# Two attention units moved into the last query projection, and the cache copies moved to ScalarE's queue in the convolution stage

## The chip, the cores and the metric

The kernel runs on one core of a Trainium2 chip. The core has TensorE (PE in the profile; its weight loads are PEld), VectorE (DVE), ScalarE (ACT), GpSimd (POOL) and SyncE (SP), each with its own queue of instructions, and sixteen DMA engines that serve the DMA queues of SyncE, ScalarE and GpSimd. The metric is the device time of one execution in microseconds (us).

## The reference

One decoder layer on a prompt of 1024 positions and on 8 sample sequences of 8 new positions each, all in float32. The sample group has key and value caches of three window sizes.

```python
z = jnp.einsum('nsd,de->nse', x, w_in)            # q | k | v | conv x_in, B, C | gate_a, gate_c
q = rope(q.reshape(n, s, N_GROUPS, N_SLOTS, HEAD_DIM), pos)
k = rope(k.reshape(n, s, N_GROUPS, N_SLOTS, HEAD_DIM), pos)
...
for gi, (win, dil) in enumerate(DIL_GROUPS):      # (128, 1), (512, 4), (2048, 16)
    o, lse = dilated_band_attention(q[:, :, gi], k[:, :, gi], v[:, :, gi], dil, win // dil)
y_att = combine_groups(outs, lses, xp.dtype)
z_conv = short_conv(u_ext, conv_w[layer])         # u = c_c * c_in
...
k_all = jnp.concatenate([buf[:, :, 0], k[:, :, gi]], axis=1)
v_all = jnp.concatenate([buf[:, :, 1], v[:, :, gi]], axis=1)
kv_s[gi].append(jnp.stack([k_all[:, n_all - n_prev:], v_all[:, n_all - n_prev:]], axis=2))
```

The last lines are what the cache copies are for: the sample caches are returned shifted by the 8 new rows, so of each sequence all old rows but the first 8 (120, 504 and 1016 rows of 4 KB, for 8 sequences: 52 MB) are copied from input to output in HBM. Behind these stages the layer goes on with the branch products, a layer norm, expert retrieval (PEER) and a second layer norm.

## The kernel before

The program is a row of stages, each a block of five instruction lists, one per engine, which meet at its end: load_x, prompt_attn, sample_attn, conv_gates, branches, and the later ones, which the change does not touch. Engines wait for each other by semaphores; the order on each engine is the one written down.

prompt_attn handles the 8 head slots in four pairs, s = 0 to 3. For each s it makes three projections, ri = 0 (values), 1 (keys), 2 (queries), each over NT = 9 tiles of rows (8 of the prompt, tile 8 with the 64 sample rows). For a tile TensorE runs 24 matmuls of 384 columns (project, lines 59 to 61: each float32 product is split in three), into one of three banks of PSUM, tile number modulo 3. VectorE rotates the tile out of the bank (rotate, L374 to L380) and frees it (z_free). TensorE turns the rotated tile (turn, L469), ScalarE copies it into kT or qT (copy_turn, L298 and L300).

Then come NU = 32 attention units: 16 natural ones (a query tile of one head, group 0), and 16 of residue classes (groups 1 and 2). A unit u goes through scores (TensorE, L483, into bank u modulo 3 of the same three), mask_scores (VectorE, L389), exp (ScalarE, L308), turn_probs (TensorE, L493), copy_probs (ScalarE, L316), weigh_values (TensorE, L506) and keep_out (VectorE, L396). TensorE issues scores two units ahead.

The weights of a projection, 1.5 MB, come in eight DMAs of SyncE (load, L223) into w_raw; ScalarE and VectorE split them into two parts (split_w, L289 and L359). The values' weights of the next s are loaded by SyncE after the keys of this s have been written to the outputs (keep_rows, L231 and L233), and split at u = 8, between ScalarE's copy_probs of unit 8 and its exp of unit 10. GpSimd's list in this stage (L272 to L282) waits until all weights of an s are split, issues cache copies (two in s = 0, one each in s = 1 and 2), then waits for attS and writes it to HBM.

conv_gates makes five projections for each of 8 column blocks, 40 units. A unit needs its own weights, c_raw, 512 KB in lines of 512 bytes, loaded by SyncE two units ahead (L856), split by ScalarE (L882) and VectorE (L912), and has 72 matmuls of TensorE. The stage begins with two small loads (cs_rows, L851 and L852), which TensorE turns and ScalarE copies to cs (L877). The copies' semaphore, cache_moved, is waited for only at the very end of the program.

The order of ScalarE's list in copy_turn and exp, of VectorE's in rotate and mask_scores, and of TensorE's in project, turn and scores is what the change edits.

Of the kernel before, what the change touches and what calls it, by code (L numbers as in the profile page):

```python
# [18 lines left out]
KD = D // P  # L19
# [97 lines left out]
def prompt_attn(nc, io, k):  # L117
# [17 lines left out]
    SR = 3  # L135
# [20 lines left out]
    with ExitStack() as c:  # L156
# [115 lines left out]
        @block.gpsimd  # L272
        def _(pool):
            for s in range(SP):
                pool.wait_ge(w_lo_done, s * 6 + 6)
                for g, a, b in ((0, 0, 120), (1, 0, 504)) if s == 0 else ((2, (s - 1) * 508, s * 508),) if s < 3 else ():
                    pool.dma_start(io[f"o_kv{g}_sample"][0, :, a:b].rearrange("b r w s2 e -> b (r w s2 e)"),
                                   io[("cache_kv_w128", "cache_kv_w512", "cache_kv_w2048")[g]][0, :, DS + a:DS + b]
                                   .rearrange("b r w s2 e -> b (r w s2 e)")).then_inc(k["cache_moved"], 16)
                pool.wait_ge(at_done, 2 * (s + 1))  # L280
                pool.dma_start(io["s_att"][s][:, :SEQ], attS[:]).then_inc(att_out, 16)  # L281
            pool.wait_ge(att_out, 16 * SP)  # L282

        @block.scalar
        def _(act):
# [44 lines left out]
            for s in range(SP):  # L330
                if s >= 1:
                    weigh_groups(s - 1)
                    turned_out(s - 1)
                    act.wait_ge(att_out, 16 * s)
                split_w(s, 1)
                act.wait_ge(z_ready, z_of(s, 0, NT - 1) + 1)
                split_w(s, 2)
                for ri in (1, 2):
                    for t in range(PT):
                        copy_turn(s, ri, t)  # L340
                exp(s, 0)
                for u in range(NU):
                    if u + 1 < NU:
                        exp(s, u + 1)
                    copy_probs(s, u)
                    if u == 8 and s + 1 < SP:
                        split_w(s + 1, 0)
# [4 lines left out]
        def _(dve):  # L352
# [68 lines left out]
            for s in range(SP):  # L421
                if s >= 1:
                    dve.wait_ge(kv_out, NKV * s)
                    dve.wait_ge(v_out, 16 * s)
                for t in range(NT):
                    keep(s, t)
                    if t == 2:
                        if s >= 1:
                            combine(s - 1)
                    if t == NT - 3:  # L430
                        split_w(s, 1)
                for ri in (1, 2):
                    for t in range(NT):
                        if t < 2:
                            dve.drain()
                        rotate(s, ri, t)
                        if t == 2 and ri == 1:
                            split_w(s, 2)
                mask_scores(s, 0)
                mask_scores(s, 1)  # L440
                for u in range(NU):
                    if u + 2 < NU:
                        mask_scores(s, u + 2)
                    if u >= 1:
                        keep_out(s, u - 1)
                    if u == 8 and s + 1 < SP:
                        split_w(s + 1, 0)
                keep_out(s, NU - 1)
# [1 line left out]

        @block.tensor
        def _(pe):
            def project(s, ri, t):
                n, zi = rows_of(t), z_of(s, ri, t)
                if zi >= 3:
                    pe.wait_ge(z_free, zi - 2)
                for kk in range(KD):
                    m = split3(pe, ps[:n, zi % 3, :W3], k["xTh"][:, kk, t * P:t * P + n], k["xTl"][:, kk, t * P:t * P + n],
                               parts(ri)[:, 0, kk], parts(ri)[:, 1, kk], kk == 0, kk == KD - 1)
                m.then_inc(z_ready, 1)  # L460

            def turn(s, ri, t):
                at = (s * 2 + ri - 1) * PT + t
# [8 lines left out]
            def scores(s, u):  # L472
                kind, where, h = units[u]
                if u >= SR:
                    pe.wait_ge(s_free, s * NU + u - SR + 1)
                q = where if kind == "N" else r_tile(where)
                need = where if kind == "N" else PT - 1 if where[1] else PT // 2 - 1
                pe.wait_ge(turn_free, (s * 2 + 1) * PT + need + 1)
# [43 lines left out]
            for s in range(SP):  # L522
                if s >= 1:
                    pe.wait_ge(s_free, s * NU)
                for ri in range(3):
                    pe.wait_ge(w_lo_done, (s * 3 + ri) * 2 + 2)
                    for t in range(NT):
                        project(s, ri, t)
                        if ri == 0 and t == 5 and s >= 1:
                            join(s - 1)  # L530
                        if ri == 1 and t == 0 and s >= 1:
                            pe.wait_ge(at_done, 2 * s)
                        if ri >= 1 and t >= 1:
                            turn(s, ri, t - 1)
                pe.wait_ge(z_free, z_of(s, 2, NT - 1) + 1)
                scores(s, 0)
                scores(s, 1)
                for u in range(NU):
                    if u + 2 < NU:
                        scores(s, u + 2)  # L540
                    if units[u][0] == "R" and units[u - 1][0] == "N":
# [272 lines left out]
def conv_gates(nc, io, k):  # L814
# [5 lines left out]
    with ExitStack() as c:  # L820
# [51 lines left out]

        @block.scalar
        def _(act):
            act.sem_inc(z_act, AJ)
            act.wait_ge(cs_ready, 1)
            act.activation(cs[:], ps[:, 7, :KD * CS].rearrange("p (j s) -> p j s", j=KD), ACT.Copy).then_inc(cs_done, 1)  # L877
# [1403 lines left out]
```

## Time and profile before

| | us |
|---|---|
| median of 3 runs | 4880.58 (4880.19 to 4886.71) |
| profiled execution | 4848.39 |
| its span | 4846.9 |
| load_x | 0 to 44 |
| prompt_attn | 44 to 930 |
| sample_attn | 940 to 1196 |
| conv_gates, its 40 units | 1197 to 1704, from 1205.9 |
| the later stages | 1704 to 4847 |

Over the span TensorE's matmuls are busy 83% of the time, VectorE 63%, GpSimd 36%, ScalarE 25%. The profile's chain that ended last holds only about 3% of the span, so it says nothing of the stages in question. The rows further down are read so: a time is counted from the span's start; the number in square brackets is the idle time of the engine just before, with what ended it; PEclk is the share of TensorE's full clock of 2.4 GHz that was granted, and of its two levels 0.5 means 1.2 GHz.

### The profile page before, as it was taken

The page shows a single profiled execution, that of the slowest core. Times are in us where ns is not written, and L with a number is a line of the kernel's source. Part 1 is how long each engine was busy: PE and PEld are TensorE (multiplying, and loading weights), DVE is VectorE, ACT ScalarE, POOL GpSimd, SP SyncE. Part 2 cuts the span into 40 slices and gives each one's busy share as a digit, 9 for nine tenths or more (in the row PEclk, how much of TensorE's full clock was granted, in tenths as well). Part 3 has the DMA queues.
Part 4 walks back from the last instruction along what each step waited for, and adds up shares of the span by engine and source line. Part 5 has one row for each costly group of instructions (what it writes and reads, how often), then busy time and mean ns, then how long its engine had stood idle before and what let it go on. Part 6 is the DMA issues. An engine that isn't in the chain of part 4 may idle for free. (4 is left out here: it accounts for less than half of the span.)

```text
span 4846.9 us, 65426 instructions
## 1 busy us (share of the span) xinstructions
PE 4006.1 (83%) x25177; PEld 3718.5 (77%) x25177; DVE 3065.5 (63%) x5902; ACT 1201.3 (25%) x2161; POOL 1762.2 (36%) x1228
## 2 busy tenths in 40 slices
PE   7898979798999988798247488888888889888883
PEld 7796969565999987587246478888888888888882
DVE  3332323321222233389989689989999999999984
ACT  1212121311111111133269212222222222222220
POOL 0000000000000001457610567766666666666644
PEclk9686969898999999888679799999999999999996
DMA  5433322362111144210014899999999999999973
GB/s 156 147 103 116 116 102 64 84 188 79 54 57 62 53 143 143 77 31 18 1 70 191 316 356 359 357 352 352 357 356 360 352 360 357 358 355 357 357 280 113
DMA packets 481064, 982.56 MB, mean 203 GB/s; under 512 B 50173, under 2 KB 264573, under 8 KB 478818
## 3 DMA queue, kind: packets, MB, share of 16 engines
q0 software_dynamic: 156704, 619.52, 34.2%
q1 hardware_dynamic: 322946, 355.12, 22.2%
q10 hardware_dynamic: 1152, 4.46, 0.2%
q8 instruction: 162, 2.65, 0.2%
q14 instruction: 100, 0.82, 0.1%
HBM read 901.43 MB, written 131.28 MB: 213 GB/s over the span
## 5 line engine op out<-in xcount | busy, mean ns | idle before, releaser
L1907 POOL DMA_INDIRECT u_row<-in_peer_u_dram,eid x512 | 789.3, 1542 | 697.0 <-DVE dots L1966 402.3
L59 PE MATMUL e_ps<-coef_h,v_h 128*128 128x288 f32 x2048 | 659.1, 322 | 248.3 <-DVE v_l L1935 203.0
L59 PE MATMUL e_ps<-hBh,u_h 128*128 128x288 f32 x2048 | 607.2, 296 | 61.3 <-DVE u_l L1928 36.3
L1982 DVE SCALAR_TENSOR_TENSOR f_row<-v_row,g_coef,f_row 128x1024 f32<-128x1024 f32 x508 | 651.7, 1283 | 4.2 <-DMA v_row<-in_peer_v_dram,eid 3.7
L59 PEld LDWEIGHTS e_ps<-coef_h,v_h 128*128 128x128 f32 x2048 | 412.9, 202 | 303.1 <-DVE v_l L1935 248.5
L1913 POOL DMA_INDIRECT v_row<-in_peer_v_dram,eid x512 | 572.1, 1117 | 197.0 <-issue 154.3
L60 PE MATMUL e_ps<-coef_l,v_h 128*128 128x288 f32 x2048 | 632.5, 309 | 0.0
L61 PE MATMUL e_ps<-coef_h,v_l 128*128 128x288 f32 x2048 | 630.5, 308 | 0.0
L1966 DVE CUSTOM_DVE_ANT_0 u_row<-u_row,h_row 128x1024 f32<-128x1024 f32 x512 | 621.7, 1215 | 9.5 <-DMA u_row<-in_peer_u_dram,eid 9.4
L61 PE MATMUL e_ps<-hBh,u_l 128*128 128x288 f32 x2048 | 606.9, 296 | 0.0
L60 PE MATMUL e_ps<-hBl,u_h 128*128 128x288 f32 x2048 | 606.7, 296 | 0.0
L59 PEld LDWEIGHTS e_ps<-hBh,u_h 128*128 128x128 f32 x2048 | 387.6, 189 | 62.1 <-DVE u_l L1928 37.0
L60 PEld LDWEIGHTS e_ps<-coef_l,v_h 128*128 128x128 f32 x2048 | 413.4, 202 | 0.0
L61 PEld LDWEIGHTS e_ps<-coef_h,v_l 128*128 128x128 f32 x2048 | 412.3, 201 | 0.0
L60 PEld LDWEIGHTS e_ps<-hBl,u_h 128*128 128x128 f32 x2048 | 387.6, 189 | 0.0
L61 PEld LDWEIGHTS e_ps<-hBh,u_l 128*128 128x128 f32 x2048 | 387.3, 189 | 0.0
L59 PE MATMUL c_ps<-xTh,c_wh 128*128 128x384 f32 (+1 forms) x960 | 317.5, 331 | 18.4 <-DVE c_wl L912 18.4
L60 PE MATMUL c_ps<-xTl,c_wh 128*128 128x384 f32 (+1 forms) x960 | 316.9, 330 | 0.0
L61 PE MATMUL c_ps<-xTh,c_wl 128*128 128x384 f32 (+1 forms) x960 | 316.8, 330 | 0.0
L1867 ACT ACTIVATE v_h<-v_raw 128x512 fp32r<-128x512 f32 x256 | 160.4, 627 | 620.2 <-PE e_ps L61 599.8
L868 POOL DMA_DIRECT2D s_gate<-gate x16 | 8.5, 531 | 760.7 <-ACT gate L899 760.7
L281 POOL DMA_DIRECT2D s_att<-attS x4 | 2.3, 570 | 765.0 <-ACT attS L327 765.0
(287 smaller groups left out, 8591.9 us busy)
## 6 DMA issues: line engine op xcount, KB each, us to landing
u_raw<-in_peer_uT_dram SPq DMA_DIRECT2D x128, 512.0 KB
v_raw<-in_peer_vQ_dram SPq DMA_DIRECT2D x256, 256.0 KB
s_g<-gate_block SPq DMA_DIRECT2D x9, 4096.0 KB, 11.2
x_gate<-s_g SPq DMA_DIRECT2D x64, 576.0 KB
out_o_kv_sample_dram<-in_cache_kv_w_dram POOLq DMA_DIRECT2D x2, 16256.0 KB, 93.7
cache<-in_cache_kv_w_dram SPq DMA_DIRECT2D x80, 256.0 KB
c_raw<-in_w_in_dram SPq DMA_DIRECT2D x40, 512.0 KB
w_raw<-in_w_in_dram SPq DMA_DIRECT2D x96, 192.0 KB, 3.8
```

The costliest lines, as they stand in the source:

```text
L59: pe.matmul(out, lh, rh, start=first, stop=False)
L60: pe.matmul(out, lh, rl, start=False, stop=False)
L61: return pe.matmul(out, ll, rh, start=False, stop=last)
L281: pool.dma_start(io["s_att"][s][:, :SEQ], attS[:]).then_inc(att_out, 16)
L868: pool.dma_start(io["s_gate"][x][j], gate[:, x]).then_inc(gate_out[x], 16)
L1867: act.activation(vh[:, n % 2], vraw[:, n % VR], ACT.Copy).then_inc(v_hi, 1)
L1907: pool.indirect_dma_start(urow[:, r % RING], None, io["peer_u"][0], bass.IndirectOffsetOnAxis(ap=eid[:, r:r + 1], axis=0)).then_inc(urow_i ...
L1913: pool.indirect_dma_start(vrow[:, r % RING], None, io["peer_v"][0], bass.IndirectOffsetOnAxis(ap=eid[:, r:r + 1], axis=0)).then_inc(vrow_i ...
L1966: dve.tensor_tensor_reduce(urow[:, r % RING], urow[:, r % RING], hrow[:, t % 2], 1.0, 0.0, ALU.mult, ALU.add, dots[:, s % 2, x:x + 1]).the ...
L1982: dve.scalar_tensor_tensor(out=f, in0=vrow[:, r % RING], scalar=coef[:, s % 2, x:x + 1], in1=f, op0=ALU.mult, op1=ALU.add).then_inc(weighe ...
```

## The change

In prompt_attn TensorE's projection can be issued in halves. The units 0 and 1 of each s start earlier: their scores stand before and in the middle of tile 8's query projection, their masks before VectorE's rotation of tile 8, their exponentials before ScalarE's last copy of the turned queries. The scores of units 0, 1 and 2 now wait for the banks of tiles 6, 7 and 8 one by one instead of for the last alone. The four cache copies leave GpSimd's list in prompt_attn and become the first instructions of ScalarE's list in conv_gates.

```diff
@@ prompt_attn, gpsimd
             for s in range(SP):
-                pool.wait_ge(w_lo_done, s * 6 + 6)
-                for g, a, b in ((0, 0, 120), (1, 0, 504)) if s == 0 else ((2, (s - 1) * 508, s * 508),) if s < 3 else ():
-                    pool.dma_start(io[f"o_kv{g}_sample"][0, :, a:b].rearrange("b r w s2 e -> b (r w s2 e)"),
-                                   io[("cache_kv_w128", "cache_kv_w512", "cache_kv_w2048")[g]][0, :, DS + a:DS + b]
-                                   .rearrange("b r w s2 e -> b (r w s2 e)")).then_inc(k["cache_moved"], 16)
                 pool.wait_ge(at_done, 2 * (s + 1))
@@ prompt_attn, scalar
                     for t in range(PT):
+                        if ri == 2 and t == PT - 1:
+                            exp(s, 0)
+                            exp(s, 1)
                         copy_turn(s, ri, t)
-                exp(s, 0)
-                for u in range(NU):
+                copy_probs(s, 0)
+                copy_probs(s, 1)
+                exp(s, 2)
+                for u in range(2, NU):
@@ prompt_attn, vector
+                        if ri == 2 and t == PT:
+                            mask_scores(s, 0)
+                            mask_scores(s, 1)
                         rotate(s, ri, t)
...
-                mask_scores(s, 0)
-                mask_scores(s, 1)
@@ prompt_attn, tensor
-            def project(s, ri, t):
+            def project(s, ri, t, rows=range(KD)):
...
-                for kk in range(KD):
+                for kk in rows:
...
-                m.then_inc(z_ready, 1)
+                if rows[-1] == KD - 1:
+                    m.then_inc(z_ready, 1)
@@ scores
                 if u >= SR:
                     pe.wait_ge(s_free, s * NU + u - SR + 1)
+                else:
+                    pe.wait_ge(z_free, z_of(s, 2, NT - SR + u) + 1)
@@ the list
-                    for t in range(NT):
+                    for t in range(NT if ri < 2 else PT):
...
-                pe.wait_ge(z_free, z_of(s, 2, NT - 1) + 1)
                 scores(s, 0)
+                project(s, 2, PT, range(KD // 2))
                 scores(s, 1)
-                for u in range(NU):
+                project(s, 2, PT, range(KD // 2, KD))
+                turn(s, 2, PT - 1)
+                turn_probs(s, 0)
+                turn_probs(s, 1)
+                weigh_values(s, 0)
+                scores(s, 2)
+                scores(s, 3)
+                for u in range(2, NU):
@@ conv_gates, scalar
+            for g, a, b in ((0, 0, 120), (1, 0, 504), (2, 0, 508), (2, 508, 1016)):
+                act.dma_start(io[f"o_kv{g}_sample"][0, :, a:b].rearrange("b r w s2 e -> b (r w s2 e)"),
+                              io[("cache_kv_w128", "cache_kv_w512", "cache_kv_w2048")[g]][0, :, DS + a:DS + b]
+                              .rearrange("b r w s2 e -> b (r w s2 e)")).then_inc(k["cache_moved"], 16)
             act.sem_inc(z_act, AJ)
```

What stands on TensorE between the last query projection and the third unit, before:

```order
L61 MATMUL a_ps<-w_parts,xTl 64x384
L469 MATMUL a_ps<-ident,qR 128x128 x3
L483 MATMUL a_ps<-kT,qT 128x128 x2
L483 MATMUL a_ps<-kT,qT 128x256
L493 MATMUL a_ps<-ident,S 128x128
L483 MATMUL a_ps<-kT,qT 128x256
L493 MATMUL a_ps<-ident,S 128x128
L506 MATMUL a_ps<-vR,PTs 128x64
```

and after (line numbers of the changed file: 471 is turn, 487 scores, 497 turn_probs, 510 weigh_values), from the middle of tile 8 on:

```order
L61 MATMUL a_ps<-w_parts,xTl 64x384
L487 MATMUL a_ps<-kT,qT 128x128
L59 MATMUL a_ps<-w_parts,xTh 64x384
...
L61 MATMUL a_ps<-w_parts,xTl 64x384
L471 MATMUL a_ps<-ident,qR 128x128 x3
L497 MATMUL a_ps<-ident,S 128x128 x2
L510 MATMUL a_ps<-vR,PTs 128x64
L487 MATMUL a_ps<-kT,qT 128x256 x3
```

The scores of unit 1 stand inside the projection and the scores of units 2, 3 and 4 in a row behind the first product with the values.

ScalarE's list at the start of conv_gates, before:

```order
L556 UNCONDITIONAL_BRANCH
L873 UNCONDITIONAL_BRANCH
L877 ACTIVATE cs<-c_ps 128x152
L878 UNCONDITIONAL_BRANCH
L878 ISA
```

and after:

```order
L884 UNCONDITIONAL_BRANCH
L887 DMA out_o_kv_sample_dram<-in_cache_kv_w_dram 8x8x15360
L887 DMA out_o_kv_sample_dram<-in_cache_kv_w_dram 8x32x16128
L887 DMA out_o_kv_sample_dram<-in_cache_kv_w_dram 8x32x16256 x2
L892 ACTIVATE cs<-c_ps 128x152
```

The four copies stand ahead of the copy to cs and of every split of c_raw; their pattern, 8 sequences outermost, is the one that GpSimd's had.

## Rows read from the trace of the kernel before

**Rows 1.** The page's granted TensorE clock in 40 slices, tenths of full.

```profile
PEclk9686969898999999888679799999999999999996
```

**Rows 2.** By stretch: busy us of PE, PEld, DVE, ACT, POOL, then PEclk, DMA share, GB/s.

```profile
165.00:190.00 25.00, 23.83 (x76) 15.68 (x76) 7.10 (x33) 8.29 (x31) 0.00 (x0) 0.55 0.51 218
396.00:420.00 24.00, 22.71 (x76) 15.35 (x76) 7.36 (x34) 8.61 (x31) 0.00 (x0) 0.57 0.49 196
630.00:645.00 15.00, 13.81 (x76) 9.30 (x76) 6.90 (x33) 8.14 (x30) 0.00 (x0) 1.00 0.51 202
862.00:877.00 15.00, 14.09 (x80) 9.65 (x80) 7.88 (x37) 9.58 (x35) 0.00 (x0) 1.00 0.08 21
...
669.00:739.00 70.00, 69.85 (x256) 57.20 (x257) 17.65 (x67) 22.43 (x67) 0.00 (x0) 0.50 0.05 6
877.00:915.00 38.00, 37.45 (x253) 30.98 (x252) 15.71 (x63) 21.76 (x62) 0.00 (x0) 1.00 0.04 2
```

**Rows 3.** Timeline of PE: the three long waits in prompt attention (start, us, engine, line).

```profile
202.31 0.69 PE L493 MATMUL a_ps<-ident,S 128*128 128x128 f32 x2 [12.45 <-ACT S L308]
...
437.09 0.69 PE L493 MATMUL a_ps<-ident,S 128*128 128x128 f32 x2 [16.68 <-ACT S L308]
...
669.15 0.69 PE L493 MATMUL a_ps<-ident,S 128*128 128x128 f32 x2 [24.52 <-ACT S L308]
```

**Rows 4.** Timeline of ACT around the wait of s = 2.

```profile
642.26 0.38 ACT L316 ACTIVATE PTs<-a_ps 128x256 f32<-128x256 f32 x1 [0.52 <-PE a_ps L493]
664.70 1.48 ACT L289 ACTIVATE w_parts<-w_raw 128x1536 fp32r<-128x1536 f32 x1 [22.05 <-DMA w_raw<-in_w_in_dram]
667.12 1.48 ACT L289 ACTIVATE w_parts<-w_raw 128x1536 fp32r<-128x1536 f32 x1 [0.94 <-DMA w_raw<-in_w_in_dram]
668.51 0.49 ACT L308 ACTIVATE S<-S,stat 128x256 f32<-128x256 f32 x1
```

**Rows 5.** Timeline of SyncE's queue: the issue of w_raw, s = 0 and s = 2.

```profile
131.38 65.24 SPq L223 DMA_DIRECT2D w_raw<-in_w_in_dram  x8
...
594.10 69.38 SPq L223 DMA_DIRECT2D w_raw<-in_w_in_dram  x8
```

**Rows 6.** The cache copies among the DMA issues: count, KB each, median us to landing.

```profile
out_o_kv_sample_dram<-in_cache_kv_w_dram POOLq DMA_DIRECT2D x2, 16256.0 KB, 93.7
...
out_o_kv_sample_dram<-in_cache_kv_w_dram POOLq DMA_DIRECT2D x1, 16128.0 KB, 90.6
...
out_o_kv_sample_dram<-in_cache_kv_w_dram POOLq DMA_DIRECT2D x1, 3840.0 KB, 28.5
```

**Rows 7.** DMA queues from 140 to 180 us: packets, MB, share of 16 engines.

```profile
q0 software_dynamic: 134, 8.64, 49.9%
q1 hardware_dynamic: 134, 0.06, 0.5%
```

**Rows 8.** The same from 2499 to 2512 us, where SyncE writes one s_g block.

```profile
q1 hardware_dynamic: 144, 4.19, 75.3%
```

**Rows 9.** Timeline of PE where the projection ends and the units begin, s = 1.

```profile
396.81 0.92 PE L483 MATMUL a_ps<-kT,qT 64*128 64x128 f32 x6 [0.84 <-DVE qR L376]
398.21 0.33 PE L493 MATMUL a_ps<-ident,S 128*128 128x128 f32 x1 [0.48 <-ACT S L308]
```

**Rows 10.** Timeline of SyncE's queue, VectorE and PE where the convolution stage begins.

```profile
1196.96 0.36 SPq L851 DMA_DIRECT2D cs_rows<-in_state_conv_dram  x1
...
1198.08 61.46 SPq L856 DMA_DIRECT2D c_raw<-in_w_in_dram  x8
...
1206.06 1.23 DVE L912 TENSOR_TENSOR c_wl<-c_raw,c_wh 128x1024 fp32r<-128x1024 f32 x1 [0.29 <-ACT c_wh L882]
...
1205.90 0.68 PE L59 MATMUL c_ps<-xTh,c_wh 128*128 128x384 f32 x1 [5.60 <-DVE c_wl L912]
...
1220.58 0.34 PE L59 MATMUL c_ps<-xTh,c_wh 128*128 128x384 f32 x1
```

## The prediction

> **What bounds the kernel now.** The stretches to read are prompt attention (45 to 915 us, four head-slot pairs s = 0 to 3, which I call slots) and the start of the convolution stage (from 1197 us); nothing after that is edited. The chain that ended last names only the tail of the program, so I read the stretches themselves, in the order of the groups.
>
> The page's row of the granted clock [rows 1] dips in slices 2, 4 and 6 (counted from 1) and stays at 9 later. The table by stretches [rows 2] says what the dips are. Each slot ends with 32 attention units. Up to the place where ScalarE splits weights (behind unit 8) TensorE has the same 76 matmul records in slots 0, 1 and 2: they take 25 and 24 us in slots 0 and 1 at a mean clock of 0.55 and 0.57, and 15 us in slot 2 at 1.00. The other units take 70 us at 0.50 (slot 2; slots 0 and 1 read alike) and 38 us at 1.00 in slot 3. So half clock (1.2 instead of 2.4 GHz) costs 10 us before the split and 32 us behind it. TensorE is busy nearly throughout, so in attention it is the bound at half clock; it stands still only at one place in slots 0, 1 and 2, before the turn of unit 10, for 12.45, 16.68 and 24.52 us, 53.65 in all [rows 3].
>
> ScalarE holds it there. In slot 2 it copies unit 8's probabilities until 642.64, then waits 22.05 and 0.94 us for w_raw, splits the next slot's value weights in two pieces of 1.48 us, and goes on at 668.51 [rows 4]. The loads are late because SyncE's issue of them stands for 65 us in slot 0 and 69 in slot 2 (slot 1's queue stands for 65 us as well) [rows 5]. These stands are the cache copies': 52 MB in four issues that land 28.5, 90.6 (behind the first) and 93.7 us after their issue [rows 6]. In 40 us of the first pair the copy's queue moved 134 pieces of 8.64 MB, that is 64 KB each, and SyncE's queue also 134 pieces, of 512 bytes each, at a DMA share of 50% [rows 7]. Piece for piece, then, on the engines that the copy uses, half of the sixteen: SyncE gets 134 / 40 = 3.35 of its small pieces a microsecond there while a copy lasts.
>
> **The copies leave prompt attention.** GpSimd loses four issues; it only waits there for attS, so that is worth nothing itself. The loads land some 50 us before unit 8 and no longer wait. What stays of the stall is ScalarE's two splits, 2 x 1.48 = 2.96 us. In slot 2 ScalarE was away from its chain for 668.51 - 642.64 = 25.87 us and TensorE idle for 24.52 [rows 3, 4], so 1.35 us is absorbed and 1.6 us of idle stays. Gain: 53.65 - 3 x 1.6 = 48.8 us.
>
> **The first two units move into the last projection.** TensorE does the score of unit 0 before tile 8's projection, of unit 1 in its middle, and turns the last q tile after it; VectorE masks before it rotates tile 8; ScalarE takes both exponentials before its last copy of q. No matmul is added. Before, TensorE idled 0.84 us for the rotation and 0.48 us for the exponential [rows 9], so at most 1.3 us a slot is to be had. Behind the new order stands a wait of its own: the copy of unit 0's probabilities queues on ScalarE behind the last q copy, and unit 0's product with the values waits for it. Bounds 0 and 1.3 us, I take 0.7, for four slots 2.8 us. The new waits on z_free for units 0 to 2 ask for rotations of tiles 6, 7 and 8; the first is a tile old, the second ends during the half projection, so I cost them at nothing; if the second were late it would cost some tenths of a microsecond.
>
> What that idle does to the clock weighs more. [...] The edit halves it, so I count the clock as kept up to unit 8 in slots 0 and 1: 10 + 9 = 19 us. At unit 8 the split then idles TensorE for 1.6 us, more than the gap that twice lowered the clock. I take it that it falls there in slots 0, 1 and 2, and the later units stay at 70 us as now. Slot 3 has no split and stays. Attention in all: 48.8 + 19 + 2.8 = 71 us less.
>
> **The copies enter the convolution stage.** ScalarE issues all four as its first instructions, at about 1197.3, beside SyncE's rows at 1196.96 and ahead of the first c_raw load at 1198.08 [rows 10]. In one queue they last 0.7 + 90.6 + 93.7 + 93.7 = 279 us by [rows 6], a few less since landing latencies overlap: 275 to 279, until about 1474. ScalarE's issues themselves I bound by nothing and by the stand of SyncE's queue [rows 5]; they need not matter, as the work behind them waits for c_raw anyway. A c_raw load is 512 KB in lines of 512 bytes, 1024 pieces, half of them on the engines that copy: 512 / 3.35 = 153 us. Now two such loads land before 1206. With the copies the first lands near 1352, and unit 0 runs under their cover; the second would need 306 us, so it lands when the copies end, near 1474. Split by ScalarE (about 1.06 us) and VectorE (1.23) follow, and unit 1 of 40 starts near 1477 instead of 1220.58 [rows 10]. Everything behind it shifts: +257 us. Nothing covers it: the 40 units are TensorE's dense work and each needs its own load. Below: if one or two loads slip through before the first big piece, one or two units more are done under cover, 12 us each (233). Above: if ScalarE's queue stands too, unit 0 isn't covered, 14.7 us more (272).
>
> No DMA that ScalarE issues before has large pieces, so whether a hardware queue hands over 64 KB whole rests on the nearest row: SyncE's queue, of the same kind, moved 4.19 MB in 144 entries, 16 of them mere completions, that is 32 KB apiece and uncut [rows 8]. I take them as whole.
>
> The Trainium skill (DMA: Bandwidth & Descriptors, SWDGE vs HWDGE vs iDMA) puts the boundary at which a DMA engine changes queues at preferably 4096 bytes. The trace disagrees where it can be read, with 134 pieces against 134. By that rule a small line would wait for a sixteenth of such a piece and the loads would be hidden; that is the fourth rival.
>
> **Sum.** 4848.4 (profiled execution; the span is 1.5 us less) - 71 + 257 = 5034. The median of the runs, 4880.6, lies 32 us above the profiled one; the same difference on it gives **5066 us**.
>
> **Rivals.**
> 1. The clock is lost early. If the halved gap still lowers it, 19 us come back, and in slot 3, whose timing the edit moves and which held it by the same luck, 10 + 32 = 42 us are lost: up to 5066 + 61 = 5127. For it: two of four gaps did so. Chance 0.2.
> 2. The clock survives the split. Then 32 us less in each slot where it does: 5034, 5002 or 4970. For it: the gap of slots 2 and 3 was survived at 1.3 us; against: 1.6 us is longer and stands in one piece. Chance 0.2.
> 3. ScalarE's queue spreads each copy over all sixteen engines. They would take half the time, some 138 us, and the stage loses 120 instead of 257: 4930. Against: the outermost count of the copies' pattern is 8 and isn't changed, and under it the DMA share was 50%. Chance 0.05. The Trainium skill (same page, Why a DMA increments its semaphore by 16) states that the number of engines divides that outermost count, which would make it eight on this queue as well; the share of 50% agrees for GpSimd's.
> 4. The other side: the hardware queue breaks the copies into pieces so small that a c_raw load still takes less than a unit's 12 us. The point of decision is one foreign piece per line: 64 lines an engine, so pieces under 12 / 64 = 0.19 us instead of the 2.4 us that 64 KB take (8 engines x 40 us / 134). Then the stage loses some 3 us: 4880.6 - 71 + 3 = 4812, and 4717 with the clock held throughout. Against it: [rows 7, 8]. Chance 0.1.
> That the edit doesn't do what it says (the loads in attention still late) would leave 49 us there and end near 5115; since no copy is queued before 1197, I hold it for part of the first rival's range.
>
> **How the numbers follow.** Forecast 0.45 (5042 to 5085 by the bounds of its terms), rivals 0.2, 0.2, 0.05, 0.1. Range 4965 to 5115: it takes in the second rival whole and most of the first, and leaves out the third, the fourth and the end of the first. A measurement of this kernel tells about 0.2%, 10 us, from no change. Faster is the fourth rival alone and a little of the third with the clock held: 0.11; within 0.2%: 0.02; slower: 0.87.
>
> **What would show it.** In prompt attention SyncE's queue rows of 65 and 69 us are gone and the w_raw waits of ScalarE with them; the TensorE idle at unit 8 is 1 to 2 us in slots 0 to 2; the mean clock is 1.00 over the first 15 us of each slot and 0.50 behind the split. In the convolution stage ScalarE waits twice for c_raw, some 150 us from 1200 on and some 105 us behind unit 0, TensorE with it, and a DMA share of 50% for 275 us; from unit 1 on the units follow at 12 us as before. If instead ScalarE's waits for c_raw are a few microseconds, my piece-for-piece reading doesn't carry over to this queue, and the time comes out below 4880.

## Result, and the profile after

The changed kernel takes 5045.03 us in the median of five runs (5029.95 to 5080.43), the kernel before 4880.58 (4843.87 to 4887.6) in the five beside it: ratio 1.0364, 95% interval 1.0317 to 1.0412. It is slower, by 164 us in the medians, whose ratio is 1.0337. One run of this document, late16_split's of 4831.73 us, took 2.4% more than the fastest of its kernel, and the ratios leave it out. The profiled execution of after took 5080.43 us and is the slowest of its five, the one of before (4848.39) is near its fastest, so the traces differ by 232 us; where the other 68 us lie is part of what follows.

The page of after: the clock in 40 slices (tenths of full), and under it the busy share of the DMA engines.

```profile
PEclk9696877896579999988858969999999999999996
DMA  3020210643531113421002499999999999999983
```

**Prompt attention.** By stretch, after (busy us of PE, PEld, DVE, ACT, POOL, then PEclk, DMA share, GB/s): the start of the units in s = 0 and s = 3, and the rest of s = 3.

```profile
165.00:190.00 25.00, 23.68 (x88) 16.64 (x87) 11.88 (x41) 13.32 (x40) 0.00 (x0) 0.61 0.05 12
...
811.00:836.00 25.00, 24.13 (x86) 16.70 (x86) 8.06 (x37) 10.05 (x36) 0.00 (x0) 0.60 0.05 12
...
836.00:900.00 64.00, 64.00 (x238) 52.78 (x237) 14.40 (x56) 19.84 (x56) 0.00 (x0) 0.50 0.03 2
```

The clock falls within 6 us behind the last projection in all four slots, in slot 3 too, which held it in [rows 2]. The DMA share is 0.05 where it was 0.51. The idle that was to be halved, PE at the start of the units of s = 0:

```profile
165.91 0.43 PE L510 MATMUL a_ps<-vR,PTs 128*128 128x64 f32 x2 [0.59 <-ACT PTs L311]
...
168.12 0.44 PE L497 MATMUL a_ps<-ident,S 128*128 128x128 f32 x2 [0.72 <-ACT S L303]
```

It is 0.59 + 0.72 = 1.31 us, against 0.84 + 0.48 = 1.32 in [rows 9]. Before, TensorE waited for the rotation and for the first exponential; now it waits for ScalarE's copy of the first probabilities and for the exponential of unit 2. The idle moved and kept its size. The loads are in time, as forecast: SyncE's queue issues w_raw in 4.46 us instead of 65 [rows 5], and ScalarE splits without a wait.

```profile
128.68 4.46 SPq L223 DMA_DIRECT2D w_raw<-in_w_in_dram  x8
```

```profile
181.74 2.85 ACT L284 ACTIVATE w_parts<-w_raw 128x1536 fp32r<-128x1536 f32 x2
```

At half clock, as here, TensorE doesn't stand at the split at all; the long waits of [rows 3] have no successor.

**The convolution stage.** ScalarE, SyncE's queue and PE where it begins, after:

```profile
1179.08 16.85 ACTq L887 DMA_DIRECT2D out_o_kv_sample_dram<-in_cache_kv_w_dram  x4
1196.06 0.30 ACT L892 ACTIVATE cs<-c_ps 128x152 f32<-128x152 f32 x1 [33.69 <-issue]
1346.98 1.28 ACT L897 ACT_TABLE_LOAD   x1 [150.62 <-DMA c_raw<-in_w_in_dram]
...
1447.37 1.06 ACT L897 ACTIVATE c_wh<-c_raw 128x1024 fp32r<-128x1024 f32 x1 [98.03 <-DMA c_raw<-in_w_in_dram]
```

```profile
1180.19 290.49 SPq L867 DMA_DIRECT2D c_raw<-in_w_in_dram  x6
```

```profile
1350.72 0.68 PE L59 MATMUL c_ps<-xTh,c_wh 128*128 128x384 f32 x1 [168.46 <-DVE c_wl L927]
```

```profile
1449.81 0.68 PE L59 MATMUL c_ps<-xTh,c_wh 128*128 128x384 f32 x1 [84.99 <-DVE c_wl L927]
```

ScalarE waits for c_raw twice, 151 and 98 us; the two loads land 166 and 266 us after their issue at 1180 and 1181. Unit 1 begins 549.3 us behind the last attention unit (900.5, the end of the last weigh_values) where before it was 1220.58 - 914.5 = 306.1: 243 us. The queues from 1200 to 1240 us, packets, MB, share:

```profile
q10 hardware_dynamic: 144, 8.77, 50.6%
q1 hardware_dynamic: 144, 0.07, 0.6%
```

144 pieces of 61 KB in the mean on ScalarE's queue against 144 lines of 512 bytes on SyncE's: one for one, on half of the engines, as in [rows 7]. The 4096 bytes of the Trainium skill (DMA: Bandwidth & Descriptors, SWDGE vs HWDGE vs iDMA) don't show here on a hardware queue either.

### The profile page after: what moved, and what is told of

Its sections match the earlier page's. It is cut to its first block and busy times, and to the rows that moved or that the text cites. A ratio compares the mean times of both kernels' runs of the same rounds, so it can differ in the third digit from the quotient of the medians.

```text
span 5078.9 us, 65433 instructions
## 1 busy us (share of the span) xinstructions
PE 4050.7 (80%) x25177; PEld 3755.6 (74%) x25177; DVE 3063.0 (60%) x5902; ACT 1200.5 (24%) x2161; POOL 1753.7 (35%) x1224
## 3 DMA queue, kind: packets, MB, share of 16 engines
q8 instruction: 162, 2.65, 0.2%
## 5 line engine op out<-in xcount | busy, mean ns | idle before, releaser
L59 PEld LDWEIGHTS c_ps<-xTh,c_wh 128*128 128x128 f32 x960 | 183.9, 192 | 267.4 <-issue 182.2
L927 DVE TENSOR_TENSOR c_wl<-c_raw,c_wh 128x1024 fp32r<-128x1024 f32 x40 | 48.7, 1225 | 504.1 <-ACT c_wh L897 501.5
```

The costliest lines, as they stand in the source:

```text
L59: pe.matmul(out, lh, rh, start=first, stop=False)
L927: dve.tensor_tensor(wl[:, i % 2], raw[:, i % 2], wh[:, i % 2].bitcast(F32), ALU.subtract).then_inc(w_lo, 1)
```

## The experiments

All kernels are read in the same way. "Attention" is the sum over the four slots from the first turn_probs to the end of the last weigh_values, from the profiled execution; "rest" is that execution's time less this sum. Without the stalls at unit 8 a slot takes some 52 us at full clock, 83 to 85 if the clock falls at the split, and 88 to 92 if it falls within 6 us of the start. The experiments ran in three lots, each beside before on the same chip, whose medians there were 4844.47 (the first four), 4870.33 (conv_) and 4868.18 us (late16); ratios are against before in the same lot, and times of different lots are compared by their traces. Each rest is read from one execution: those of the three kernels with after's copies (after, copies_only, clock_fill) differ by up to 15 us, so that much of a rest is noise.

| kernel | median (runs) | profiled | slots | attention | rest |
|---|---|---|---|---|---|
| before | 4880.58 (4843.87 to 4887.6) | 4848.39 | 104.8, 108.3, 106.9, 50.6 | 370.6 | 4477.8 |
| after | 5045.03 (5029.95 to 5080.43) | 5080.43 | 90.3, 90.3, 90.3, 90.4 | 361.2 | 4719.2 |
| before_again | 4874.3 | 4874.3 | 104.0, 101.9, 104.4, 92.0 | 402.3 | 4472.0 |
| attn_only | 4844.98 (4827.87 to 4883.06) | 4879.33 | 104.6, 106.5, 106.7, 90.3 | 408.1 | 4471.2 |
| copies_only | 5082.72 (5080.65 to 5084.37) | 5084.19 | 91.8, 91.6, 83.7, 91.6 | 358.7 | 4725.5 |
| clock_fill | 5021.43 (5016.02 to 5028.85) | 5016.02 | 85.3, 82.7, 85.3, 52.2 | 305.5 | 4710.5 |
| conv_pool64 | 5010.46 (4984.91 to 5036.02) | 4984.91 | 89.1, 85.0, 84.9, 51.9 | 310.8 | 4674.1 |
| conv_pool4k | 4920.78 (4898.09 to 4943.47) | 4898.09 | 92.3, 85.0, 84.9, 51.9 | 314.0 | 4584.1 |
| conv_act4k | 4992.76 (4990.2 to 4995.31) | 4995.31 | 89.1, 85.0, 85.0, 51.9 | 310.9 | 4684.4 |
| conv_act16 | 4962.71 (4938.32 to 4987.1) | 4987.1 | 87.5, 91.9, 90.4, 90.4 | 360.2 | 4626.9 |
| late16 | 4781.57 (4771.55 to 4835.25) | 4771.55 | 85.0, 84.9, 85.0, 51.9 | 306.7 | 4464.9 |
| late16_fill | 4780.25 (4778.81 to 4783.36) | 4778.81 | 83.7, 85.3, 85.3, 52.2 | 306.4 | 4472.4 |
| late16_split | 4751.27 (4719.51 to 4751.36, and 4831.73) | 4751.36 | 51.9, 51.9, 89.1, 91.9 | 284.7 | 4466.7 |
| late16_fill_split | 4679.25 (4673.26 to 4686.8) | 4673.35 | 52.2, 52.2, 52.2, 52.2 | 208.8 | 4464.6 |

### A second trace of before

> The kernel before once more, for a second trace. Its runs lie in two clusters, 4844 to 4848 and 4880 to 4888 us. Theory: the clusters are whether TensorE keeps its full clock in the attention units of one slot (32 to 42 us a slot). Then a profiled run near 4880 shows one slot more at half clock than the first trace (slot 3, or slot 2 before unit 8), one near 4848 shows the same as the first. Rival: the 37 us lie elsewhere (a DMA wait in a later stage), and the attention units read as in the first trace at either time.

It took 4874.3 us. The beginning and the rest of slot 3:

```profile
851.00:866.00 15.00, 14.84 (x46) 9.84 (x46) 4.09 (x20) 6.37 (x25) 0.00 (x0) 0.53 0.08 20
880.00:942.00 62.00, 62.00 (x229) 50.91 (x229) 13.98 (x54) 19.28 (x55) 0.00 (x0) 0.50 0.03 2
```

Slot 3 is at half clock here and took 92.0 us, 41 more than the 50.6 of the first trace; the rests of the two traces agree within 6 us. The other slots changed too: slot 1, which had lost the clock at its start, holds it here up to the stall (101.9 us against 108.3), and slot 2 loses it 2.5 us behind its start. The same program holds or loses the clock from run to run. The median of before is then probably that of a kernel with slot 3 at half clock: 4880.58 - 4477.8 gives 403 us of attention, near this trace's 402, and the trace that I predicted from had 371. Only two of before's runs have a trace.

### The two parts of the change apart

attn_only has the new order, and GpSimd's copies where they were in before. copies_only has the old order and

```diff
@@ prompt_attn, gpsimd
-                    pool.dma_start(io[f"o_kv{g}_sample"]... .then_inc(k["cache_moved"], 16)
@@ conv_gates, scalar
+            for g, a, b in ((0, 0, 120), (1, 0, 504), (2, 0, 508), (2, 508, 1016)):
+                act.dma_start(io[f"o_kv{g}_sample"]... .then_inc(k["cache_moved"], 16)
```

> The new attention order, with the copies on GpSimd in prompt attention as before. Theory: the order of the first two units is worth nothing by itself (idle of 1.3 us a slot before and after) and the clock is lost in every slot some 6 us behind the first unit; the three stalls at unit 8 (12 to 25 us) stay: between 0 and +30 us against the kernel before, 4880 to 4910, all four slots at half clock. Rival (the prediction's step): the halved idle keeps the clock up to unit 8 in slots 0 and 1, 22 us less, near 4860.

> The old attention order, with the four copies on ScalarE's queue at the start of the convolution stage. Theory: the whole loss lies in the copies. The convolution stage is about 248 us longer, up to its unit 1, and the three stalls in prompt attention (54 us) are gone: 4881 + 248 - 36 to 54, or 5075 to 5093 if nothing else changes, 5045 if the clock does as in the changed kernel. Rival: part of the loss comes from the new order of the first units; then it is clearly below 5045, near 5020.

attn_only against before: 0.9981 (0.9941 to 1.0022) over ten and thirteen runs, both spread over some 55 us: the new order alone is worth nothing that shows, the lower end of what I expected. I was wrong that every slot loses the clock at the start: slots 0 and 2 held it for 16.5 and 15.3 us, up to the stall. Its idle at the start of the units, in slot 1, which lost it, is again 0.59 + 0.73 us:

```profile
395.44 0.43 PE L515 MATMUL a_ps<-vR,PTs 128*128 128x64 f32 x2 [0.59 <-ACT PTs L316]
...
397.67 0.44 PE L502 MATMUL a_ps<-ident,S 128*128 128x128 f32 x2 [0.73 <-ACT S L308]
```

copies_only against before: 1.0459 (1.0403 to 1.0515), a median inside the 5075 to 5093 us that I expected. Its rest is 4725.5, that of after 4719.2: the loss sits in the copies' new place. With the old order and no copies in prompt attention the clock was lost early in three slots of four. Over all traces without filling matmuls (the next section) the clock outlived the start in 4 of 12 slots in the old order and in 17 of 32 in the new one. Whether the new order makes the loss rarer I can't say from that: one trace of the new order holds all four slots (late16), two hold none (after, conv_act16).

### Filling the idle

clock_fill is after with matmuls into free banks, whose results are overwritten:

```diff
+            def fill(bank, n):
+                for _ in range(n):
+                    pe.matmul(ps[:, bank, :W3], k["xTh"][:, 0, :P], k["xTh"][:, 0, :W3], start=True, stop=True)
...
                 turn_probs(s, 1)
+                fill(7, 3)
                 weigh_values(s, 0)
                 scores(s, 2)
                 scores(s, 3)
+                fill(3, 4)
```

> The changed kernel with seven matmuls of 128x384 (fp32r) more in each slot, in the two places where TensorE idles between the last projection and unit 2: three before the first product with the values, four before the turn of unit 2. Their results are overwritten. They take as long as the idle, about 1.2 us. Theory A: the idle of 1.3 us is what lowers the clock. Then it stays full at least to the split at unit 8 (10 us less a slot, 5045 - 40 = 5005), and, if the split of 3 us doesn't lower it, throughout (42 us less a slot, 5045 - 168 = 4877). Theory B: the units themselves, small turns and products with gaps between them, don't hold the clock, idle or not: the clock falls a few us behind the last projection all the same, 5045 within 10.

Three stretches: the start and the rest of s = 0, and the whole of s = 3.

```profile
166.00:177.00 11.00, 10.94 (x61) 7.33 (x60) 5.67 (x25) 6.72 (x25) 0.00 (x0) 1.00 0.10 27
181.00:250.00 69.00, 68.94 (x253) 56.20 (x253) 17.63 (x66) 22.38 (x66) 0.00 (x0) 0.50 0.04 4
...
792.00:842.00 50.00, 50.00 (x322) 39.77 (x322) 21.83 (x91) 29.84 (x90) 0.00 (x0) 1.00 0.06 8
```

The clock now holds over the start in all four slots, and in slot 3 to its end. In slots 0 to 2 it falls at the split, 16 to 18 us behind the start, beside this idle of PE at unit 10 (s = 0):

```profile
181.06 0.69 PE L497 MATMUL a_ps<-ident,S 128*128 128x128 f32 x2 [1.30 <-ACT S L303]
```

So theory A holds up to the split, and the split is a second cause, which late16_split tests below. The gain over after is 64 us between the profiled executions, 56 of them in attention. In the runs it isn't clear of noise: 1.0339 (1.0283 to 1.0396) against 1.0364 (1.0317 to 1.0412), on different chips. Some of after's runs, it seems, had the clock over the start without the filling, as conv_pool64's trace of the same attention code has in three slots.

### Queue, size of the pieces, number of engines

Four kernels move the same bytes at the start of the convolution stage. conv_pool64 issues after's four copies from GpSimd. The 4 KB kernels issue each copy as two, of every second row (and wait for eight at the end):

```diff
+                for h in range(2):
+                    pool.dma_start(io[f"o_kv{g}_sample"][0, :, a + h:b:2].rearrange("b r w s2 e -> b r (w s2 e)"), ...
```

conv_act16 turns the pattern, 32 chunks outermost:

```diff
-                act.dma_start(... .rearrange("b r w s2 e -> b (r w s2 e)"),
+                act.dma_start(... .rearrange("b r w s2 e -> b (r w s2 e)").rearrange("b (c n) -> c b n", c=32),
```

> The changed kernel with the same four copies, in the same 64 KB pieces, issued by GpSimd instead of ScalarE at the start of the convolution stage. Theory: the loss is piece for piece arbitration between 64 KB pieces and 512-byte lines, whatever queue has the pieces: the wait for the first c_raw stays near 150 us, unit 1 starts as late as with ScalarE (within 10 us), the time within 15 us of the changed kernel. Rival: ScalarE's queue is what makes it (its 13.9 us issue, a hardware queue beside a hardware queue): then the waits are clearly shorter.

> As conv_pool64, but each copy as two DMAs of every second row, so that its pieces are rows of 4 KB; the bytes, the queue and the eight engines are the same. Theory: a small line waits for one foreign piece, now a sixteenth as long (2.4 us / 16 = 0.15 us); the first c_raw lands after some 64 x 0.17 = 11 us instead of 153, the copies still run for about 280 us or a little more beside the 40 units, and the stage is 5 to 40 us longer than without copies: some 4820 to 4860. Rival: the engines' bytes are what counts (each queue gets its share by bytes or the copy goes first): the delay stays near 250 us.

> The same 4 KB pieces, issued by ScalarE. [...] Delay 200 to 270 us as with 64 KB. Rival: the issue doesn't stand, the delay is that of conv_pool4k (5 to 40 us).

> The changed kernel with the copies' pattern turned, 32 chunks outermost and the 8 sequences inside, same 64 KB pieces (30 KB for the smallest), on ScalarE's queue. Theory: the outermost count of 8 is what kept the copies on eight of the sixteen engines. With 32 they use sixteen, last 138 to 145 us, and every line of c_raw meets them: the first load would need 2 x 153 us, so both loads land when the copies end; unit 1 starts 120 to 140 us late instead of 248: near 4930. Rival: the number of engines doesn't come from the outermost count: the share stays 50% and the time that of the changed kernel.

I read the delays from the rests, against the 4467 us that the four late16 kernels, which have no copies in that stage, average: after +252, conv_pool64 +207, conv_act4k +217, conv_act16 +160, conv_pool4k +117. The runs, two of each, are too few to rank the four: against before conv_pool64 is 1.0302 (1.014 to 1.0465), conv_act4k 1.0266 (1.0161 to 1.0371), conv_act16 1.0204 (1.0046 to 1.0362), conv_pool4k 1.0118 (0.9967 to 1.0269).

conv_pool64, queues from 1160 to 1200 us:

```profile
q0 software_dynamic: 165, 10.69, 102.4%
q1 hardware_dynamic: 165, 0.08, 0.7%
```

Still one for one, but GpSimd's queue kept all sixteen engines busy, two copies side by side, where ScalarE's kept eight. So the copies end sooner (the last piece at 1361, 231 us behind the first, against 266 in after). I had expected a first wait near 150 us and no difference between the queues within 10 us. The first wait was 119 us, with two more, of 39 and 68, behind it, and the difference in the rests is 45 us; the one for one is the same, the number of engines is not.

conv_act16, queues from 1200 to 1240 us, and ScalarE's first split:

```profile
q10 hardware_dynamic: 206, 12.91, 97.1%
q1 hardware_dynamic: 205, 0.10, 1.2%
```

```profile
1342.68 1.28 ACT L897 ACT_TABLE_LOAD   x1 [163.49 <-DMA c_raw<-in_w_in_dram]
```

On ScalarE's queue the outermost count decides the number of engines, as the Trainium skill has it (DMA: Bandwidth & Descriptors, Why a DMA increments its semaphore by 16). Both loads of c_raw land when the copies end, at 1342. But twice the engines aren't twice the rate: 12.91 MB in 40 us against 8.77, a piece takes 3.1 us (median) instead of 2.4. The wait is 164 us and not the 138 to 145 that I expected.

conv_pool4k, ScalarE and GpSimd:

```profile
1152.90 1.28 ACT L898 ACT_TABLE_LOAD   x1 [15.46 <-DMA c_raw<-in_w_in_dram]
...
1258.74 1.28 ACT L915 ACT_TABLE_LOAD   x1 [45.28 <-POOLq L880]
```

```profile
1257.62 4.74 POOL L877 DMA_DIRECT2D out_o_kv_sample_dram<-in_cache_kv_w_dram  x3 [116.82 <-issue]
```

With 4 KB pieces the first load is waited for 15 us instead of conv_pool64's 119, on the same queue and with the same bytes. The cleanest pair is conv_act4k and after, on ScalarE's queue and eight engines both; the median time from issue to landing of the first two loads of c_raw, conv_act4k first:

```profile
c_raw<-in_w_in_dram SPq DMA_DIRECT2D x2, 512.0 KB, 21.8
...
c_raw<-in_w_in_dram SPq DMA_DIRECT2D x2, 512.0 KB, 216.4
```

The first of them landed after 16 us against 166. The size of the foreign piece is the cause of the stall. What remains in conv_pool4k, 117 us against the 5 to 40 that I expected, has other causes: GpSimd stands 117 us between its issues and frees the gate buffers late (L880), PE idles 36.6 us at unit 5 for it, and another 41 at unit 10, before which ScalarE waited 49.55 us for the gate writes that queue behind the copies. Those two are 73 us more than before's waits at these units. Most of the rest is loads that still come late: PE waits 14 us more at unit 0 and 20 in all at units 3 to 9.

conv_act4k shows the same standing on ScalarE:

```profile
1128.51 216.68 ACTq L888 DMA_DIRECT2D out_o_kv_sample_dram<-in_cache_kv_w_dram  x8
```

The 13120 pieces, 1640 for each of eight engines, hold up the issuing engine for 217 us and the splits with it, and the delay is inside the 200 to 270 us expected, though the loads were there. After's 104 pieces for each engine held it for 17 us.

### Copies where no DMA is wanted, and a clock that holds

late16 is after without copies in the convolution stage, and with

```diff
@@ retrieve, sync, behind the loop that loads q_raw
+            for g, a, b in ((0, 0, 120), (1, 0, 504), (2, 0, 508), (2, 508, 1016)):
+                sp.dma_start(... .rearrange("b (c n) -> c b n", c=32), ...
```

The _split kernels cut the split at unit 8 in pieces of half the size, one in every second unit:

```diff
@@ prompt_attn, scalar
-                    if u == 8 and s + 1 < SP:
-                        split_w(s + 1, 0)
+                    if u in (8, 10, 12, 14) and s + 1 < SP:
+                        split_piece(s + 1, u // 2 - 4)
@@ prompt_attn, vector
-                    if u == 8 and s + 1 < SP:
-                        split_w(s + 1, 0)
+                    if u in (11, 13, 15, 17) and s + 1 < SP:
+                        split_piece(s + 1, (u - 11) // 2)
```

> The changed kernel's attention, with the copies taken out of the convolution stage and issued by SyncE in the retrieval stage, behind its last load of q_raw (2252 us in the kernel before, after which its DMA share was 0.00 until the stage's end near 2478), in the turned pattern of conv_act16 (32 chunks outermost). Theory: nothing else needs a DMA there; the convolution stage is as without copies, 247 us shorter than the changed kernel's, and the copies last 165 us and are hidden: near 4798 (4775 to 4815). Rival: something in that stage reads or writes HBM after all, or the next stage's first loads queue behind them: some tens of us more there, 4820 to 4860.

> late16 with the seven filling matmuls of clock_fill in each slot. Theory: the 24 us that clock_fill gained on the changed kernel add up with it: 5021 - 247 = 4774, 24 below late16, the clock falling only at the split in slots 0 to 2. Rival: without the copies the split is ready earlier or later and falls elsewhere; then the two don't add up.

> late16 without filling matmuls, but with the split of the next values' weights at unit 8 (ScalarE 2.85 us, VectorE 3.43 us in one go) cut in four pieces a side, one every second unit (ScalarE at units 8 to 14, VectorE at 11 to 17). Theory: the split's idle (1.3 us at full clock) only matters where the clock got as far as unit 8 at its full level; in most slots it is lost before, in the idle between the projection and unit 2. So little is gained: 0 to 30 us below late16. Rival: the transition's idle is lost or kept by chance and the split decides; then 40 us or more.

> Both: the filling matmuls and the split in pieces. Theory: these are the two idles that lower the clock in the attention units, and without them it stays full in all four slots, as it did in slot 3 of clock_fill (66 us against 84 to 87 in slots 0 to 2): some 59 us below late16_fill, near 4715. Rival: the turns and small products don't hold the clock for 60 us once a piece of the split or anything else opens a smaller gap: the clock falls somewhere behind unit 8, 4740 to 4775.

Against before, on one chip: late16 0.987 (0.980 to 0.994), late16_fill 0.9833 (0.9775 to 0.989), late16_split 0.9738 (0.9663 to 0.9813), late16_fill_split 0.9624 (0.9581 to 0.9667). Only the last is faster by more than 2% with its whole interval. In late16 the copies are issued at 2175 and done at 2342 us, at the full rate of sixteen engines (first row), and the rest of the program doesn't feel them: 4465 us. The row of [rows 10]'s stage, PE's first unit, is back at a wait of 5.68 us (second).

```profile
2185.00:2342.00 157.00, 66.46 (x376) 60.72 (x375) 139.78 (x811) 51.00 (x53) 104.29 (x37) 0.67 0.98 326
```

```profile
1131.93 0.68 PE L59 MATMUL c_ps<-xTh,c_wh 128*128 128x384 f32 x1 [5.68 <-DVE c_wl L923]
```

late16's median is where I expected it (4775 to 4815). late16_split tells most of the clock. Its slots 0 and 1 are at full clock throughout, slots 2 and 3 lose it at the start. The idle of PE, first in slot 0, then in slot 2:

```profile
165.21 0.43 PE L527 MATMUL a_ps<-vR,PTs 128*128 128x64 f32 x2 [0.59 <-ACT PTs L319]
...
167.43 0.44 PE L514 MATMUL a_ps<-ident,S 128*128 128x128 f32 x2 [0.73 <-ACT S L311]
...
514.52 0.43 PE L527 MATMUL a_ps<-vR,PTs 128*128 128x64 f32 x2 [0.59 <-ACT PTs L319]
...
516.74 0.44 PE L514 MATMUL a_ps<-ident,S 128*128 128x128 f32 x2 [0.73 <-ACT S L311]
```

```profile
168.00:190.00 22.00, 22.00 (x138) 16.74 (x138) 13.14 (x51) 16.48 (x53) 0.00 (x0) 1.00 0.08 10
...
518.00:540.00 22.00, 22.00 (x72) 15.62 (x72) 5.98 (x28) 9.38 (x30) 0.00 (x0) 0.50 0.01 3
```

The same idle to the hundredth, once with the clock kept and once lost. An idle of 1.3 us is a gamble in this place; what decides it in a given slot I haven't settled. The split in one piece was none: in all 16 slots, over seven traces, that reached it at full clock and without a stall of loads, the clock fell there. With the split in pieces the slots that reached it so, 0 and 1 here and 0 to 2 of late16_fill_split, kept the clock to their end, so the split's idle is shown as the second cause. With the filling as well, the gamble is gone, in this trace and by the spread of the runs; three of late16_fill_split's four slots (of the fourth the same):

```profile
340.00:391.00 51.00, 50.94 (x327) 40.17 (x326) 25.67 (x98) 32.96 (x97) 0.00 (x0) 1.00 0.06 8
515.00:566.00 51.00, 50.94 (x328) 40.21 (x326) 25.64 (x97) 32.93 (x97) 0.00 (x0) 1.00 0.06 8
690.00:741.00 51.00, 50.94 (x327) 40.24 (x326) 22.65 (x93) 30.18 (x93) 0.00 (x0) 1.00 0.06 8
```

Its six runs lie within 14 us. Of late16_split's four, three lie within 32 us and the fourth 80 us above them. The filling alone brings no better median (4780.25 against 4781.57, not the 24 us expected) but a spread of 5 us instead of 64; late16's profiled run had all four starts at full clock without it. The pieces alone bring 30 us, at the edge of the 0 to 30 expected and not clear of noise, and keep the gamble; together they bring 102. My 4715 for the last was too high because I took slot 3 of clock_fill at 66 us, with some projection in it; a slot is 52, three slots save 98.

## Why the prediction was right or wrong

The forecast of 5066 us stands 21 above the median and inside its range. It is right in its sign and in the cause of the loss, the copies' new place, which copies_only shows alone. That the sum came so near is in part luck: of its two terms the copies' is sound, and the attention's is nearly right in the median for a reason that is half not mine.

- **The copies in the convolution stage** (+257, bounds 233 to 272): 243 us up to unit 1, 241 in the rests of the two traces, 252 against the kernels without copies. Right in mechanism too: eight engines, one for one, two waits for c_raw with unit 0 between them, 151 and 98 us against "some 150" and "some 105"; from its issue the first load took 166 us, not 153. The term is 5 to 16 us too large, since the copies last 266 us and not 275 to 279. The first two, for which I had 91.3 us from [rows 6], take 97: their 28.5 and 90.6 overlapped before, when both ran side by side. The two of 93.7 take 169 together and not 187; the median of their pieces is 2.40 us in after and was 2.65 to 2.70 in before.
- **The issues of ScalarE** "may stand": 16.85 us for the four, under the wait for c_raw, free as said.
- **The stalls at unit 8** (-48.8): gone, in all three slots. Where the clock is full at the split an idle of 1.30 us stays (clock_fill, late16), against my 1.6; where it is at half none does.
- **"The edit halves it, so I count the clock as kept up to unit 8."** This is the step that failed. The idle is 1.31 us before and after; I had looked at the waits that the edit takes away and not worked out those that its own order makes, although I had named one of them, the product of unit 0 behind the last q copy. The 2.8 us of the shorter transition aren't there either. The size of this step was off as well: the 10 and 9 us a slot were read in the old order, and in the new one a slot that loses the clock at its start takes 90.3 us and one that keeps it to the split 85.0, so the 19 us would have been about 11 even with the clock kept.
- **"Slot 3 has no split and stays."** It didn't in after's trace nor in before's second. It holds in some runs and not in others, as the first rival says. In the profiled execution that rival is the whole of the attention: all four slots lose the clock at the start, 361 us against my 370.6 - 71 = 300.
- **"It falls there in slots 0, 1 and 2", at the split.** Right, where the clock gets as far: 83 to 85 us a slot in clock_fill and late16, and 85 in slots 1 and 2 of conv_pool64, which runs after's attention code as it is and shows the forecast's pattern but for slot 0 (310.8 us in all).
- **The median.** I added the 32 us between profile and median as a constant. By before's second trace they are slot 3 at half clock (41 us, less 9 in slots 1 and 2), and four of the five runs of before lie in the upper cluster. After's four other runs, which have no trace, imply, by their times less its rest of 4719.2, attention of 311 to 328 us; the median's is 326. So against a median of before with 403 the attention is 77 us shorter and the rest 241 longer, 164 in all, near my -71 and +257. Two errors cancel, and that is luck: the gain that I gave to the edit's shorter idle comes in part from slot 3, which before's median seems to lose and some of after's runs to hold. That last step is inferred from times alone.
- **The other rivals.** Sixteen engines would have given a smaller loss, as conv_act16 shows (+160 in the rest; I had said 120), and small pieces take the stall away (15 us for the first load), but not the rest of the cost while GpSimd or ScalarE issues them. Neither is what the change does.
- **Two readings.** The clock row of [rows 1] doesn't stay at 9 behind prompt attention; it reads 8, 6 and 7 in slices 17 to 23, which the change doesn't touch. And before, after and attn_only spread over 44 to 55 us from run to run, so the 10 us at which I wanted to tell a change from none were too few.

## What to carry to other kernels

Here a bulk copy in pieces of 64 KB held up each load of small lines that shared its engines, one piece for each line: put such a copy where no DMA is awaited, over all sixteen engines, rather than at the start of a stage that waits for each of its loads. An edit that is to remove an idle has to be followed to the idle of the new order; if they are of one size, nothing is gained. Where a clock is kept or lost by an idle of a microsecond, profile more than once before a gap between runs is called a constant. Fill or break up all of the gaps, the one with work that is thrown away, the other by cutting the instruction that makes it: here one gap without the other brought 0 to 30 us, both 102.

## What was not expected of the hardware

- An idle of 1.3 us in the attention units lowered the clock from 2.4 to 1.2 GHz in some slots and not in others, equal to 0.01 us and in the same run. Seven matmuls that took up 1.2 us kept it up in all twelve slot starts of the three traces that had them (clock_fill, late16_fill, late16_fill_split). Once low, the clock stayed low for the rest of the slot's units, 61 to 99 us where no stall stood in them, though TensorE was busy in nearly all of it, and rose between 3 us before and 11 us behind their end.
- GpSimd's queue ran two copies of outermost count 8 side by side on sixteen engines, ScalarE's ran them one behind the other on eight (102.4% against 50.6% of sixteen engines' time), from the same pattern.
- Eight engines moved 8.77 MB in 40 us, sixteen 12.91: 219 and 323 GB/s, 1.47 times.
- The issuing engine stands when many pieces are outstanding: ScalarE for 17 us with 104 pieces for each of eight engines, for 217 with 1640; with 64 for each of sixteen four issues took 2.7 us in all (conv_act16, ScalarE; late16, SyncE). Where the limit lies stays open: when the stand ended, 97 pieces for each engine had not yet started in after, 331 in conv_act4k.
